# Second expert layer: output weights issued by ScalarE, behind the evictions, instead of by SyncE

### Which function is being tuned?

```python
def hier_moe(h, w_rg, w_re, w_e_in, w_e_out):
    ...
    gate = (grp_w[:, None, None] * grp_onehot[:, :, None] * within[:, None, :]).reshape(-1, N_EXPERTS)
    y = jnp.zeros((b * l, d), f32)
    for e in range(N_EXPERTS):
        a, v = jnp.split(xt @ w_e_in[e], 2, axis=-1)
        y = y + gate[:, e:e + 1] * ((jax.nn.silu(a) * v) @ w_e_out[e]).astype(f32)
    return y.reshape(b, l, d).astype(h.dtype)
```

### Which lines change?

The first four output weights of the second layer stay with SyncE. The loop that issued the other 28 leaves SyncE's program. ScalarE now issues them (`a.dma_start`), after it has evicted both halves of the block whose places they take, under the same semaphores `v_in`. SyncE waits for the output product of the last block but one before it loads the final gain, a wait that the old loop implied.

```diff
--- before.py
+++ after.py
@@ -554,12 +554,6 @@
                             if n < CHUNKS * NBLK[1]:
                                 sp.wait_ge(h_ps, hid_done(1, b, c))
                                 load_chunk(1, n)
-                        after = [e for e in in_order if V_NUM[1][e] >= NV and in_order[V_NUM[1][e] - NV] in BLOCKS[1][b]]
-                        if after:
-                            sp.wait_ge(y_ps, out_done_at(1, b))
-                        for e in after:
-                            load_expert_v(1, e)
-
                 sp.wait_ge(routed, 2 * l + 2)
                 with sp.If(sp.value_load(most_i[0:1, 0:1], min_val=0, max_val=SLOTS) > 0):
                     sp.wait_ge(h_ps, hid_done(l, NBLK[l] - 1))
@@ -589,6 +583,7 @@
             load_glu(3)
             experts(1)
 
+            sp.wait_ge(y_ps, out_done_at(1, NBLK[1] - 2))
             sp.dma_start(gain_fin, final_norm.partition_broadcast(P)).then_inc(row_in, 16)
             for t in range(NT):
                 sp.wait_ge(fin_ok, t + 1)
@@ -965,6 +960,12 @@
                         a.activation(yrow[:, h * 512:(h + 1) * 512], bank[2 + h][:, :], ACT.Copy).then_inc(ya_ok, 1)
                     if (l, b) == (0, 0):
                         first_read_table()
+
+                    in_order = [e for block in BLOCKS[1] for e in block]
+                    for e in in_order[NV:] if l else []:
+                        if in_order[V_NUM[1][e] - NV] in BLOCKS[1][b]:
+                            slot = V_AT[1, e][0]
+                            a.dma_start(ring_v[:, slot, :, :], w_expert_out[1][e].rearrange("(k p) n -> p k n", k=2)).then_inc(v_in[slot], 16)
 
                 act.wait_ge(routed, 2 * l + 2)
                 with act.If(act.value_load(most_i[0:1, 0:1], min_val=0, max_val=SLOTS) > 0):
```

### What did one profiled run look like?

The page is one execution under the profiler, slowest core; times in us unless marked ns, Lnnn a source line. Parts: engine busy times, 40 slices in busy tenths (PEclk is TensorE's granted clock), DMA queues, the critical chain, the costliest instruction groups (busy, mean ns, idle before and its releaser), DMA issues. The chain is left out here.

```text
span 912.6 us, 11343 instructions
## 1 busy us (share of the span) xinstructions
PE 746.8 (82%) x4471; PEld 391.0 (43%) x4471; DVE 304.1 (33%) x756; ACT 138.0 (15%) x277; POOL 172.1 (19%) x323
## 2 busy tenths in 40 slices
PE   3999969999998875877797575999969777777794
PEld 3888568755465321334343154545622222122121
DVE  1263254422154313352544179123641111111113
ACT  2112224411221100000000031102101000000001
POOL 5010033200035199500002637100000000000000
PEclk9999989979979897987988795999889898889898
DMA  8852220000793599999999942367049999999971
GB/s 241 283 185 93 92 93 1 2 0 1 280 369 42 192 407 410 408 409 409 392 406 405 400 184 81 144 273 286 34 165 410 409 409 408 409 409 409 409 271 47
DMA packets 82633, 234.51 MB, mean 257 GB/s; under 512 B 19216, under 2 KB 19344, under 8 KB 82448
## 3 DMA queue, kind: packets, MB, share of 16 engines
q1 hardware_dynamic: 82576, 233.73, 66.9%
HBM read 232.67 MB, written 1.05 MB: 256 GB/s over the span
## 5 line engine op out<-in xcount | busy, mean ns | idle before, releaser
L1980 PE MATMUL bank<-ring_w,xe 128*32 128x512 f32 (+1 forms) x1200 | 148.1, 619 | 20.9 <-DMA ring_w<-in_w_expert_in 11.3
L2021 PE MATMUL bank<-ring_v,act_gT 128*32 128x512 f32 (+1 forms) x600 | 101.0, 827 | 69.0 <-DMA ring_v<-in_w_expert_out 66.9
L1980 PEld LDWEIGHTS bank<-ring_w,xe 128*32 128x32 f32 x1200 | 35.4, 113 | 119.8 <-issue 93.3
L2021 PEld LDWEIGHTS bank<-ring_v,act_gT 128*32 128x32 f32 x600 | 24.4, 145 | 131.5 <-issue 130.8
L1625 DVE TENSOR_TENSOR act_g<-act_a,bank 128x256 f32<-128x256 f32 x19 | 8.0, 421 | 210.1 <-ACT act_a L960 210.0
L2029 PE MATMUL bank<-yrow,iota_slot 128*128 128x512 f32 x152 | 74.8, 617 | 0.0
L606 POOL TENSOR_TENSOR rstd<-msq,neghalf 128x2 f32<-128x2 f32 x5 | 3.5, 703 | 376.3 <-DVE msq L1033 376.3
L1907 PE MATMUL bank<-xT,ring_w 128*128 128x256 f32 x320 | 71.5, 386 | 1.8 <-issue 1.5
L1907 PEld LDWEIGHTS bank<-xT,ring_w 128*128 128x128 f32 x320 | 61.7, 194 | 11.0 <-issue 1.9
L2177 PE MATMUL bank<-ring_w,xn 128*128 128x512 f32 x128 | 57.8, 609 | 0.0
L747 POOL TENSOR_TENSOR s5tmp<-rot_c,rot_f 128x128 f32<-128x128 f32 x64 | 27.4, 460 | 120.1 <-PE bank L2015 118.9
(11 more groups left out here) (412 smaller groups left out, 980.2 us busy)
## 6 DMA issues: line engine op xcount, KB each, us to landing
ring_w<-in_w_expert_in SPq DMA_DIRECT2D x32, 2048.0 KB, 18.5
ring_v<-in_w_expert_out SPq DMA_DIRECT2D x64, 1024.0 KB, 14.5
ring_w<-in_w_expert_in SPq DMA_DIRECT2D x40, 1536.0 KB, 20.4
ring_w<-in_w_in_even SPq DMA_DIRECT2D x7, 2048.0 KB, 8.6
ring_w<-in_w_glu SPq DMA_DIRECT2D x4, 2048.0 KB, 16.5
ring_w<-in_w_out_even SPq DMA_DIRECT2D x2, 2048.0 KB, 7.8
ring_w<-in_w_expert_in SPq DMA_DIRECT2D x4, 1024.0 KB, 18.9
res<-in_x SPq DMA_DIRECT2D x8, 128.0 KB, 2.9
```

What stands on the lines that cost most here:

```text
L1980: ins = mm(bank[0][q * rows:(q + 1) * rows, :], xe[:, k, q * rows:(q + 1) * rows], w(k), start=(k == 0), stop=(k == KD - 1))
L2021: ins = mm(bank[2 + h][q * rows:(q + 1) * rows, :], act_gT[:, k, q * rows:(q + 1) * rows], w(k, h), start=(k == 0), stop=(k == 1))
```

### How long did it take before?

| | before |
|---|---|
| time, median of 3 runs | 910.0 us (906.73 to 910.45) |
| profiled execution | 914.28 us, span 912.6 us |
| TensorE busy | 746.8 us (82%) |
| ScalarE busy | 138.0 us (15%) |
| bytes moved by DMA | 234.51 MB, mean 257 GB/s |
| mean granted TensorE clock | 0.898 |
| output loads (`ring_v`), 1 MiB each, issue to landing | 14.5 us median, 64 loads |
| output product (L2021): idle before it | 69.0 us, 66.9 of it put down to output loads |

### What was expected?

Transfers, not TensorE, were taken to bound the second expert layer: stream end 880.1 us plus 21.5 us behind it makes 901.6 against 912.6, 11.0 at most. Expecting 9 from the 910.0 median gave 901 us, range 894 to 910.

### What happened to the run time?

The edit hardly moved the run time (-0.45%).

The changed kernel takes 906.24 us (median of 20 runs, 900.68 to 912.49) against 910.23 us for the kernel before (20 runs). The ratio is 0.9955, with a 95% interval of 0.9934 to 0.9976: a gain of 4.0 us where 9 were forecast.

A forecast was written before the change was run, and what follows sets the result against it.

The forecast's parts named there:

- feared loss of 5%: Full stream, 204 us: two queues taking turns lower the common rate by 5%, costing 10 us and more; 916 us, slower 0.08.
- the sum behind the last wait: End of kernel: stream ends no sooner than 880.1 us, 21.5 us follow the last chunk, so 11.0 us gain at most.
- The 2 us kept back for such things: End of stage: 9 of 11.0 us expected, for some late chunk waits and last loads that may not pack tightly.
- the price on ScalarE: ScalarE, second layer: loads go 1 to 2 us later, behind the evictions; an issue takes 0.46 us in the median.
- feared delay of the silu: ScalarE, each block: a long issue, 3.43 us at the worst, holds up the silu; 916 us, slower 0.08.

### Why was the prediction right in its direction and had twice the gain?

**The cause.** In the kernel before, all weights of the second expert layer go through one queue: for each block of three experts four chunks of input weights and three loads of output weights. The output weights of the next block stand behind input chunks that are needed only a block later, so TensorE idles 3.8 to 5.7 us before the output product of each of blocks 2 to 8 (two traces) while chunks pile up; near the end the lead is of no use, the stream runs dry, and 35.1 us follow with only one weight load and the final gain left to load. With the output loads in a queue of their own, the load that a block waits for lands 14.1 us after its issue instead of 17.1 (behind block 3, issued 0.4 us after the first load in both kernels), blocks take 20.3 us instead of 23.0, TensorE uses up the lead by block 7, the stream lasts almost to the last chunk's product, and 22.8 us stand behind it. The stage, from SyncE's first refill of a chunk's place in that layer to the end of the kernel, took 232.3, 232.6 and 232.5 us in three traces with the second queue (one of them with SyncE's old wait kept in place, so it is not that SyncE's program no longer waits) and 239.6 and 239.5 us in two traces without it. That is 7 us, and it needs the whole of the change: with the second queue for the first 18 loads alone the lead of 10.9 us went back in one wait of 16.5 us and the kernel took 913.2 us; for the last 10 loads alone the blocks had no time to catch up, and it took 911.5 us, against 910.4 for the kernel before.

**Right: transfers pace the stage and their common rate does not change.** It was 409 GB/s over 170 us with one queue and with two. The feared loss of 5% did not come. The Trainium skill, page "DMA: Bandwidth & Descriptors", section "Issuing engines are not separate DMA queues", says that DMAs of all issuing engines run on the same 16 DMA engines and interleave, and that starting them from several engines at once saves only the time it takes to issue them. The same page of the Trainium skill, section "Queues, rings and completion order", says that each DMA engine takes turns between the queues that have work. The traces agree on the shared rate, and their landings fit the turns: three output loads in the second queue landed 5.1 us apart, 206 GB/s, while the chunks took 27.0 us to land instead of 20.4. They do not agree that only issue time is saved: the load that a block waited for was issued no sooner and landed 3 us sooner, because the order in which bytes arrive changed, and the stage's 7 us came from that.

**Wrong in size: the sum behind the last wait.** The prediction added the gain up from the end of the stream. It allowed 11.0 us at most, as the stream ends 2.6 us later and 21.5 us follow it in place of 35.1, and it expected 9. Measured, the stream lasted 5.0 us longer and 22.8 us followed. The terms: the load of the final gain (0.52 MB) also went inside the stream, which the sum had left out, 0.52 / 409 GB/s = 1.3 us; the first 30 us ran at 367 instead of 380 GB/s, 0.39 MB or 1.0 us, because the first block's hidden product took 9.7 us instead of 8.4 at a lower clock, and its output loads went out 16.4 instead of 15.2 us after the refill (this is not of the change: with the old single queue in the first blocks one run had 9.7 us and 364 GB/s, with the second queue there another had 8.4 us and 380 GB/s); and TensorE took up the last chunk 1.3 us after the stream had ended. Together 3.6 us, which leaves 7.4; 7.3 was measured in that pair of traces. The 1.3 us show that the last chunk was not what TensorE waited for at the end, as the sum had it. Its last wait for a chunk was for the last one of block 9, 39.3 us before the end, with one of 1.83 us for output weights 34.1 us before the end; in two more traces with the second queue the chunk wait was the last one, 38.1 us before the end. The 2 us kept back for such things were too few.

**Wrong: that what the stage gains, the kernel gains.** The prediction carried the stage's gain over to the median, and this is the larger part of the miss: of the 9 us, 1.7 were missing in the stage and 3.3 between the stage and the median. The medians moved by 4.0 us, and by 3.4 and 4.3 in two more comparisons (4.1, 4.7 and 4.4 us by the ratios), while the stage gained 7 in every trace. Ahead of the stage both kernels execute the same instructions, yet the first refill fell at 667.2 and 673.0 us in two executions of the kernel before, and at 668.2, 672.8 and (with SyncE's wait kept) 674.7 us in three with the whole second queue. The early executions had a granted clock of 0.97 from 100 to 200 us, the late ones 0.91:

```profile
100.00:200.00 100.00, 87.78 (x543) 68.05 (x541) 44.26 (x81) 29.37 (x55) 21.96 (x14) 0.97 0.09 31
```

```profile
100.00:200.00 100.00, 88.29 (x528) 68.56 (x527) 42.28 (x78) 28.38 (x54) 20.94 (x13) 0.91 0.08 30
```

(The first is of the second trace of the kernel before, refill at 667.21 us; the second of the repeat of the changed kernel, refill at 672.83. The clock is the third number from the end.) Execution time is 1.7 us above the span, so if the stage's length is the same in all executions, the medians put the usual refill at 910.2 - 1.7 - 239.5 = 669.0 us before and at 906.2 - 1.7 - 232.4 = 672.1 us after. By this estimate, some 3 us of the stage's 7 are given back ahead of it. It is not shown: the stage was measured in traced executions alone, five of them. No experiment tried why the changed kernel should reach the stage later, or whether the stage gains less in other executions; that stays open.

**Wrong, at no cost: the price on ScalarE.** The loads were to go out 1 to 2 us later, behind the evictions. They were issued within 0.01 us of the second eviction's start (684.58 and 684.59 us) and 0.07 us after the end of the output product, which is where SyncE had issued them before (688.20 and 688.27). An issue took 488 ns in the median and 830 at most, and ScalarE had 10 us to spare in each block, so the feared delay of the silu did not appear either.

**What the clock is worth here.** In the kernel before, the output product ran 5.2 to 6.6 us behind each long wait instead of 3.64. Six matmuls put ahead of each of these waits kept the clock at 1.00 from 720 to 860 us and every product there at 3.64 us, and the kernel took 910.8 us, against 909.2 beside it: where transfers pace the stage, the quicker product earned nothing. Behind the last wait it counts: block 9's product started 205.5 us after the refill there and 205.4 in the kernel before, but ran 5.34 us, behind a longer wait, instead of 3.64, and the stage took 242.0 us instead of 239.5. With the second queue for the last 10 loads alone it was the same, 5.34 us and 241.5.

### What carries over to other kernels?

Where the DMA engines are full and one queue carries loads of different urgency, look at the lead of each kind when TensorE waits; here a second queue did not add bandwidth, it bought the urgent kind an equal turn. What that is worth is how much work stands behind the end of the stream, before and after, less the bytes that move inside it: count every late load, and ask which transfer TensorE waits for last. A lead is won a few us per block and can be lost in one wait, so the new order has to hold from the first full block to the last.

### What did the runs show that was not expected?

- Loads that are put back into a full queue pay all at once: with the last 10 output loads behind the chunks again, 16.53 us of idle stood before one product, after four blocks that had each saved about 2.7 us.
- Ahead of the change, with the same instructions, eight traces of six kernels were of two kinds: first refills at 667.2 to 668.9 us with a granted clock of 0.97 from 100 to 200 us, and at 670.2 to 674.7 us with 0.91. That is as large as the effect under study, and two single traces (12.1 us apart) overstated a change of 4.0 us threefold. Whether all executions are of these two kinds is not shown: the 20 times of the changed kernel lie spread over 12 us.
